# Gate and up projections by seven half-size products, with 1/rms multiplied into h

**Profiler page.** One profiled execution on the slowest core, in us unless ns is written; L12 is line 12 of the kernel. 1 busy time (PEld: TensorE's weight loads), 2 busy tenths in 40 slices (PEclk: granted clock), 3 DMA queues, 4 the chain that ended last, 5 costly groups with the idle time before them and its releaser, 6 DMA issues.

```text
span 2851.1 us, 36267 instructions; the slowest of 8 cores (2816.4 to 2851.1 us)
## 1 busy us (share of the span) xinstructions
PE 2778.9 (97%) x13337; PEld 1322.8 (46%) x13596; DVE 1034.4 (36%) x1649; ACT 548.9 (19%) x1040; POOL 139.5 (5%) x254
## 2 busy tenths in 40 slices
PE   6999999999999999999999999999999999999996
PEld 2456545544444444444444444444444444444443
DVE  4444333542221333222244653363221232222236
ACT  4300334530000111000143013461000000000012
POOL 2000000000000000000000000000000000000001
PEclk8889999999999999999999999999999999999998
DMA  9678976754444465444469345143444435444343
GB/s 229 104 129 154 202 182 168 181 102 83 75 79 80 100 127 106 86 73 76 69 164 236 63 96 152 64 90 65 83 74 79 81 63 89 74 74 77 71 73 135
DMA packets 63868, 306.96 MB, mean 108 GB/s; under 512 B 7248, under 2 KB 8400, under 8 KB 37584
## 3 DMA queue, kind: packets, MB, share of 16 engines
q0 software_dynamic: 37344, 242.53, 46.3%
q1 hardware_dynamic: 26352, 62.09, 6.9%
HBM read 492.58 MB, written 26.74 MB: 182 GB/s over the span
## 4 chain that ended last, share of the span: by engine, by line
PE 95%; DMA 3%; DVE 1%; issue 1%; POOL 0%; ACT 0%; DVEq 0%; ACTq 0%; POOLq 0%; SPq 0%
PE ps L570 58%; PE ps L760 21%; PE ps L701 4%; PE ps L591 4%; PE ps L724 3%; PE ps L521 1%; DMA wsl<-w_v 1%; PE ps L549 1%; PE ps L537 1%; DMA wsl<-w_u 1%; DVE xT L1010 1%; PE ps L497 0%; PE ps L561 0%; DMA wsl<-vwo_s 0%; PE ps L687 0%
## 5 line engine op out<-in xcount | busy, mean ns | idle before, releaser
L570 PE MATMUL ps<-hT,wsl 128*128 128x512 bf16 x6515 | 1444.5, 381 | 7.8
L570 PEld LDWEIGHTS ps<-hT,wsl 128*128 128x128 bf16 x6656 | 653.6, 98 | 793.4 <-issue 43.5
L760 PE MATMUL ps<-ym,wsl 128*128 128x512 bf16 x2759 | 606.1, 379 | 3.0
L760 PEld LDWEIGHTS ps<-ym,wsl 128*128 128x128 bf16 x2816 | 275.5, 98 | 332.7 <-issue 1.1
L957 ACT ACTIVATE sgt<-sgt 128x512 f32<-128x512 f32 x176 | 110.6, 630 | 1379.8 <-DVE sgt L1241 1379.8
L1241 DVE TENSOR_TENSOR sgt<-ps,rstd 128x512 f32<-128x512 f32 x176 | 121.8, 692 | 469.9 <-PE ps L570 464.0
L1266 DVE TENSOR_TENSOR xT<-ps,xT 128x512 f32<-128x512 f32 x192 | 132.8, 692 | 436.5 <-PE ps L760 436.5
L1252 DVE TENSOR_TENSOR ym<-ps,sgt 128x512 bf16<-128x512 f32 x176 | 121.7, 692 | 341.1 <-PE ps L570 341.1
L570 PE MATMUL ps<-ym,wsl 128*128 128x512 bf16 x1000 | 220.6, 379 | 1.3
L1002 DVE TENSOR_TENSOR sqacc<-sqacc,sq 128x512 f32<-128x512 f32 (+1 forms) x255 | 170.3, 668 | 10.0 <-ACT sq L794 5.0
L570 PEld LDWEIGHTS ps<-ym,wsl 128*128 128x128 bf16 x1024 | 100.2, 98 | 119.8
(11 more groups left out here) (114 smaller groups left out, 1024.6 us busy)
## 6 DMA issues: line engine op xcount, KB each, us to landing
wsl<-w_gate POOLq DMA_DIRECT2D x44, 1024.0 KB, 10.4
wsl<-w_up POOLq DMA_DIRECT2D x44, 1024.0 KB, 8.8
xst<-x SPq DMA_DIRECT2D x128, 256.0 KB, 5.7
wsl<-w_down POOLq DMA_DIRECT2D x32, 1024.0 KB, 7.9
wsl<-w_out POOLq DMA_DIRECT2D x16, 1024.0 KB, 10.2
y<-xT SPq DMA_DIRECT2D x32, 512.0 KB, 10.4
wsl<-w_down POOLq DMA_DIRECT2D x16, 768.0 KB, 7.0
xT<-x POOLq DMA_DIRECT2D x16, 512.0 KB, 34.4
```

Of the source, the lines that this page charges most:

```text
L570: m = pe.matmul(ps[:, b, :], lhsT=w[:, k, cc * 128:(cc + 1) * 128], rhs=src[:, k, :], start=(k == 0), stop=(k == KC - 1))
L760: m = pe.matmul(ps[:, b, :], lhsT=w[:, k * PW + cc * 128:k * PW + (cc + 1) * 128], rhs=hid[t][:, k, :], start=(k == 0), stop=(k == nf - 1))
```

**Old kernel.**

| | before |
|---|---|
| time, median of 3 runs | 2854.73 us (2853.75 to 2863.22) |
| the profiled execution's own time | 2852.62 us |
| its span on the slowest core | 2851.1 us |
| TensorE busy | 2778.9 us (97%) |
| VectorE busy | 1034.4 us (36%) |
| ScalarE busy | 548.9 us (19%) |
| GpSimd busy | 139.5 us (5%) |
| mean granted clock of TensorE, cores 0 to 7 | 0.984 to 0.996 |
| HBM read, written | 492.58 MB, 26.74 MB |

**Reference program.**

```python
D_MODEL = 2048; BATCH = 4; SEQ = 4096; D_FF = 5632

def rmsnorm(x, g):
    x32 = x.astype(jnp.float32)
    y = x32 * lax.rsqrt(jnp.mean(x32 * x32, axis=-1, keepdims=True) + EPS)
    return (y * g.astype(jnp.float32)).astype(x.dtype)

def swiglu(h, w_gate, w_up, w_down):
    return (jax.nn.silu(h @ w_gate) * (h @ w_up)) @ w_down

# parallel head groups: pooling mixer | spatial-gating mixer
h = rmsnorm(x, norm_mix_g[l])
...
x = x + jnp.concatenate([y_pool, y_sgu], axis=-1) @ w_out[l]
# memory cross-attention
...
x = x + memory_cross_attention(h, m, w_q[l], w_k[l], w_v[l], w_o[l])
# channel mixer
h = rmsnorm(x, norm_ffn_g[l])
x = x + swiglu(h, w_gate[l], w_up[l], w_down[l])
return rmsnorm(x, final_norm_g)
```

**Patch.** The 42 gate and up panels of a pass after the first two are computed by Strassen's scheme. h of both token tiles is a 2x2 block matrix (two tiles by two halves of the 16 chunks), and a panel is a 2x2 block matrix too (the two halves of the chunks by two blocks of 128 columns). Seven products of 8 matmuls each take the place of eight. Their inputs are blocks and sums of blocks: three sums of h are kept in a buffer of their own and two differences overwrite blocks of h, once a pass; five sums or differences are formed by VectorE for each panel, one panel ahead, three in a buffer of their own and two in the slot. The products of a panel are summed in three banks of PSUM, partly by accumulation onto a bank that ScalarE or VectorE has read in between, partly by VectorE. 1/rms is multiplied into h ahead of the FFN, by VectorE (7 and 13 chunks of the two tiles) and GpSimd (9 and 3), and no longer into the results. The FFN goes in groups of 8, 12, 12 and 12 blocks. The order of the attention's output panels changes so that the first tile is done earlier. The squares for the second pass's first norm are summed during the down panels of the second group. The buffers of 1/rms, of squares, of the position-mixing and pooling weights and of the bias lie in the buffer of the sums of h, and the last three are loaded again in the second pass.

```diff
-FF_GROUPS = [(0, 16), (16, 16), (32, 12)]
+FF_GROUPS = [(0, 8), (8, 12), (20, 12), (32, 12)]
...
+HALF = KC // 2
+
+SUMS_AFTER = 1
+
+PRODUCTS = (2, 5, 4, 1, 3, 7, 6)
+BANK_OF = {2: 0, 4: 0, 7: 0, 5: 1, 3: 1, 6: 1, 1: 2}
...
+BY_POOL = [list(range(7, 16)), [13, 14, 15]]
...
+PV = [[(0, 0), (1, 0), (0, 1), (2, 0), (3, 0), (1, 1), (2, 1), (3, 1)],
+      [(0, 0), (1, 0), (2, 0), (3, 0), (0, 1), (1, 1), (2, 1), (3, 1)]]
...
+def products_of(gi):
+
+    f0, nf = FF_GROUPS[gi]
+    first = 1 if gi == 0 else 0
+    return [(name, f0 // 2 + i) for i in range(first, nf // 2) for name in ("gate", "up")]
...
+        hx = sb("hx", [128, 3, HALF, T], BF16)
+        wx = sb("wx", [128, 2, 3, HALF, 128], BF16)
...
+
+        H11, H12 = hT[:, 0, 0:HALF, :], hT[:, 0, HALF:KC, :]
+        H21, H22 = hT[:, 1, 0:HALF, :], hT[:, 1, HALF:KC, :]
+        MOVING = {1: hx[:, 0, :, :], 2: hx[:, 1, :, :], 3: H11, 4: H22, 5: hx[:, 2, :, :], 6: H21, 7: H12}
+
+        def blocks(j):
+
+            w = wsl[SLOT[j]][:, :].rearrange("p (k n) -> p k n", k=KC)
+            return w[:, 0:HALF, 0:128], w[:, 0:HALF, 128:256], w[:, HALF:KC, 0:128], w[:, HALF:KC, 128:256]
+
+        def stationary(m, j, n):
+
+            b11, b12, b21, b22 = blocks(j)
+            extra = wx[:, n % 2, :, :, :]
+            return {1: extra[:, 0], 2: b11, 3: b12, 4: b21, 5: b22, 6: extra[:, 1], 7: extra[:, 2]}[m]
...
+            def normalise(p, t, c):
+
+                gp.wait_ge(*gained.at(p, t, c))
+                gp.wait_ge(*rstd_done.at("ffn", p, t))
+                gp.tensor_tensor(out=hT[:, t, c, :], in0=xst[gains[0] % 4], in1=rstd[t], op=ALU.mult
+                                 ).then_inc(*pool_normed.tick(p, t, c))
...
+                p = SLOT_OF[what].index(j)
+                if what == ("gate", 0):
+                    for c in BY_POOL[0][0:3]:
+                        normalise(p, 0, c)
...
+                for i, t in PV[p]:
...
+                            stat("ffn", p, 0)
...
+                def product(name, q, n, m):
+
+                    _, j = panel(p, name, q)
+                    r = BANK_OF[m]
+                    opens = m in (1, 2, 5)
+                    if opens:
+                        bank("made", p, name, q, r)
+                    if n == 0:
+                        if m in (3, 4):
+                            for c in range(HALF):
+                                pe.wait_ge(*h_normed(p, m - 3, (m - 3) * HALF + c))
+                        else:
+                            pe.wait_ge(*h_sums.at(p, m))
+                    if m not in (2, 5):
+                        pe.wait_ge(*prepared.at(p, n, m))
+                    if m == 4:
+                        pe.wait_ge(*act_out.at("second", p, name, q))
+                    if m == 3:
+                        pe.wait_ge(*dve_out.at("second_fifth", p, name, q))
+                    if m in (7, 6):
+                        pe.wait_ge(*(act_out if name == "gate" else dve_out).at("crossed", p, name, q, m == 6))
+                    w = stationary(m, j, p * PER_PASS + n)
+                    for k in range(HALF):
+                        mm = pe.matmul(ps[:, banks.bank["made", p, name, q, r], :], lhsT=w[:, k, :],
+                                       rhs=MOVING[m][:, k, :], start=(opens and k == 0),
+                                       stop=(k == HALF - 1 and m in (7, 6, 1)), skip_group_check=True)
+                    mm.then_inc(*summed.tick("product", p, name, q, m))
...
+                                    if name == "gate" and cc == 0:
+                                        ready = lambda k: h_normed(p, t, k)
+                                    over_chunks(w, hT[:, t], p, t, cc, ready, name, p, t, cc)
...
+                        landed(j)
+                        for m in PRODUCTS:
+                            product(name, q, n, m)
+                        close(j)
                     for i, t in (LAST_DOWN[p] if gi == LAST else PLAIN):
                         w, j = panel(p, "down", gi, i)
                         if t == 0:
@@ -756,7 +905,7 @@
                             b = bank("dn", p, gi, t, oc)
...
+                        act.wait_ge(*pool_normed.at("buffer", gains[0] - 4))
+                    act.activation(out=xst[gains[0] % 4], in_=xR[:, t, c, :], func=AF.Copy,
...
+                            nn = tail.index((t, oc))
+                            if nn == 2:
+                                rstd_of("ffn", p, 0)
+                            if 3 <= nn < 3 + len(BY_POOL[0]):
+                                gain(0, BY_POOL[0][nn - 3])
+                    if t == 0:
+                        kv(p, "pv", i)
...
+                        act.wait_ge(*summed.at("product", p, name, q, 2))
+                        if n >= 2:
+                            act.wait_ge(*dve_out.at("made", p, *PRODUCT_PANELS[n - 2], 1))
+                        act.activation(out=chain[n % 2], in_=psum("made", p, name, q, 0), func=AF.Copy
+                                       ).then_inc(*act_out.tick("second", p, name, q))
+                        if name == "up":
+                            continue
+                        act.wait_ge(*summed.at("product", p, name, q, 4))
+                        act.wait_ge(*(dve_out.at("made", p, "up", q - 1, 1) if n > 0 else dve_out.at("up", p, 1, 1)))
+                        silu(gated[2], psum("made", p, name, q, 0), "crossed", p, name, q, False)
+                        act.wait_ge(*summed.at("product", p, name, q, 3))
+                        silu(gated[1], psum("made", p, name, q, 1), "crossed", p, name, q, True)
+                        for r in range(2):
+                            act.wait_ge(*dve_out.at("made", p, name, q, r))
+                            silu(gated[3 * r], gated[3 * r], "straight", p, name, q, r)
+                    if p == 0 and gi == SUMS_AFTER:
+                        for r in range(2):
+                            act.wait_ge(*dve_out.at("made", p, *products_of(gi)[-1], r))
+                        for n in range(32, 64):
...
+                            square(xst[n % 4], T, "mix", 1, tt, c)
                         for tt in range(2):
                             rstd_of("mix", 1, tt)
                             rtok_of("mix", 1, tt)
...
+                def normalise(t, c):
+
+                    if c == 0:
+                        dve.wait_ge(*rstd_done.at("ffn", p, t))
+                    dve.scalar_tensor_tensor(out=hT[:, t, c, :], in0=xR[:, t, c, :], scalar=gv[:, G_FFN + c:G_FFN + c + 1],
+                                             in1=rstd[t], op0=ALU.mult, op1=ALU.mult).then_inc(*normed.tick(p, t, c))
+
+                def mixed(out, in0, in1, op, m):
+                    dve.tensor_tensor(out=out.rearrange("p c n -> p (c n)"), in0=in0.rearrange("p c n -> p (c n)"),
+                                      in1=in1.rearrange("p c n -> p (c n)"), op=op).then_inc(*h_sums.tick(p, m))
...
-                    if nn % 8 == 7:
-                        kv(p, "pv", nn // 8)
+                    if t == 0 and oc % 4 == 3:
+                        kv(p, "pv", oc // 4)
...
+                for c in early:
+                    normalise(0, c)
+                for c in range(KC):
+                    dve.wait_ge(*h_normed(p, 0, c))
+                mixed(hx[:, 2, :, :], H11, H12, ALU.add, 5)
+
+                def weights(n, m):
+
+                    name, q = PRODUCT_PANELS[n]
+                    js = SLOT_OF[name, q]
+                    b11, b12, b21, b22 = blocks(js[p])
+                    extra = wx[:, (p * PER_PASS + n) % 2, :, :, :]
+                    if m == 7:
+                        dve.wait_ge(*w_land[SLOT[js[p]]].at(js[p]))
+                        if n >= 2:
+                            before = PRODUCT_PANELS[n - 2]
+                            dve.wait_ge(*summed.at("panel", SLOT_OF[before][p]))
+                        ins = dve.tensor_tensor(out=extra[:, 2], in0=b21, in1=b22, op=ALU.add)
+                    elif m == 4:
+                        ins = dve.tensor_tensor(out=b21, in0=b21, in1=b11, op=ALU.subtract)
+                    elif m == 1:
+                        ins = dve.tensor_tensor(out=extra[:, 0], in0=b11, in1=b22, op=ALU.add)
+                    elif m == 6:
+                        ins = dve.tensor_tensor(out=extra[:, 1], in0=b11, in1=b12, op=ALU.add)
+                    else:
+                        ins = dve.tensor_tensor(out=b12, in0=b12, in1=b22, op=ALU.subtract)
+                    ins.then_inc(*prepared.tick(p, n, m))
+
+                def times_gated(t, cc):
+                    dve.wait_ge(*act_out.at("gate", p, t, cc))
+                    dve.wait_ge(*summed.at("up", p, t, cc))
+                    dve.tensor_tensor(out=hid[t][:, cc, :], in0=psum("up", p, t, cc), in1=gated[2 * t + cc],
+                                      op=ALU.mult).then_inc(*dve_out.tick("up", p, t, cc))
+
+                for nn, c in enumerate(by_dve[1]):
+                    normalise(1, c)
```

(131 more changed lines are left out.)

200 lines of the change are left out of this document (107 added, 93 removed).

**Effect.** New time over old: 0.9636, so faster.

| | before | after |
|---|---|---|
| time, median | 2854.93 us | 2753.08 us |
| ratio after to before | | 0.9636 (95% interval 0.9615 to 0.9656) |
| span of the slowest core | 2851.1 us (core 0) | 2748.6 us (core 2) |
| TensorE busy | 2778.9 us (97%) | 2662.9 us (97%) |
| VectorE busy | 1034.4 us (36%) | 1393.4 us (51%) |

The medians are those of ten runs each; the ratio leaves out disturbed runs, in which the cores of one die ran at a lower clock and the time was longer (up to 3406 us). The time fell by 102 us, 3.6%. It lies inside the range of 2700 to 2765 us, 33 us above the 2720 us.

The account below looks back on a forecast made before the run. The prediction took TensorE, busy 97% of the span, to bound the FFN. Its sum was 2855 - 147 (matmuls removed) + 12 (given back) = 2720 us, with a range of 2700 to 2765 us.

Parts of the forecast that it names:

- The saving: In the FFN's 84 panels: 8 of 64 matmuls fewer each, 672 in all at 0.219 us, 147 us on the path.
- VectorE fits into a panel: VectorE's work per FFN panel: at most 11.7 us of TensorE's 12.3, with sums between 0.48 and 1.23 us each.
- The strongest way to the other side: Inside each of 84 panels VectorE's chain of waits holds TensorE up 2 us or more: 168 us, 2890 us; slower had 0.03.
- 3 to 15 us of waiting per pass at the FFN's start: At the FFN's start TensorE waits while GpSimd and VectorE normalise chunks and VectorE sums h: 3 to 15 us per pass.
- everything else is off the path: Whole kernel: work other than the removed matmuls adds no time unless VectorE can't keep up.
- the term of 12 us: The amount added back in the forecast's sum, 2855 - 147 + 12 = 2720 us.
- 2 to 4 us for group changes and reloads: Group changes and reloads were estimated to cost 2 to 4 us in all.

**Why the prediction was nearly right, and which term was too small.**

The main cause of the measured outcome is the eighth product that is no longer computed: 8 of 64 matmuls fewer in each of 84 panels. A panel took 12.08 us in place of 13.81 us, and with one product of each panel run twice the kernel took 1.017 times the kernel before in place of 0.9636, a difference of 152 us against the 145 us that 84 x 1.73 us give.

- **The saving, put at 147 us by 672 matmuls of 0.219 us.** Right: 145 us. The 0.219 us came from 49 matmuls in 10.74 us; whole panels of 64 matmuls in 13.81 us show 0.216 us.
- **VectorE fits into a panel, narrowly at the upper bound.** Right, and with room. A sum of 128x1024 bf16 took 0.68 us, where the bounds were 0.48 and 1.23 us. From 800 to 850 us the chain of one core was TensorE's products without a break. The Trainium skill's page "VectorE: DVE Perf Modes", in the section on the perf-mode tier table, puts a tensor_tensor in bf16 at twice the float32 rate (1224 against 2293 ns for 2048 elements on trn2). This trace agrees: 4096 elements took 2.29 us in bf16, while about 1050 took 1.25 us in float32.
- **The strongest way to the other side, 2 us of waiting per panel for 2890 us.** It did not happen. With one product of each panel run twice, so that 64 matmuls stood in it again, the second FFN grew by 72 us, the full price, so no wait inside a panel was near the path.
- **3 to 15 us of waiting per pass at the FFN's start.** Right in size: 9.8 us in the second pass and about 11 us in the first on the cores that lost nothing later in it. But the reason was only half seen. GpSimd's time was taken from a row of 1.72 us and compared with the tail of the attention; that GpSimd slows VectorE was not in the sum. Beside GpSimd's multiplies VectorE's instructions took 1000 and 1261 ns on average in place of 745 and 684 ns. With those multiplies cut to 8 columns both rows fell back, and the second FFN was 7 us shorter, and so was the first on its two best cores; nothing waited for GpSimd itself in the changed kernel. An instruction with one operand in PSUM did not stretch (677 and 687 ns). By the Trainium skill's page "SBUF — State Buffer", section "Who interferes with whom", a VectorE instruction with two inputs in SBUF contends with a GpSimd instruction that reads SBUF; the rows agree, and in particular the one that did not stretch.
- **The step that failed: "everything else is off the path", and the term of 12 us in the sum.** The term was too small by the prediction's own estimates: 3 to 15 us in each of two passes and 2 to 4 us more make 8 to 34 us, with the middle at 21. For everything given back the slowest core measured 43 us, beyond the top of these. About 21 us are the FFN's starts. 11.7 us came ahead of the first FFN, where the change moves panels and the prediction had no term at all: six fold panels (the products of w_o with v, 1 MB each) in a row among the scores, and the attention's output panels in another order. The kernel before with these two parts alone had the stretch at 164 to 171 us, as the change has 162 to 174, against 157 or 158 us. In the changed kernel, with the folds put back at their old places alone, the wait only moved to the output panels, and the stretch took 163 to 167 us. The last 9 us came in the down panels of the second group, on three cores, the slowest among them: 32 squares of x for the next pass are added in the first half of a phase that takes 83 us without waits, x lands about four chunks per 9 or 10 us there, and VectorE takes its additions in order, so those that free PSUM banks stood behind squares that were not there yet, and TensorE waited for them (5.2 us on the slowest core). With the squares spread over the whole phase, the first FFN was 856.6 to 857.6 us on all cores. Why x comes late on some cores and not on others stays open.
- **2 to 4 us for group changes and reloads.** Little of it is seen. The stretch from the first FFN to the second pass's first output panel, with the reloads, has the same 352.4 us. The group changes lie inside the FFNs; with GpSimd's multiplies cut to 8 columns the second FFN was 1.4 to 3.2 us above its full saving, with the group changes in it.

The granted clock has a share in what was given back. After the gap at the first FFN's start it was 0.50 in a window of 5 us, where 12 matmuls took 4.84 us in place of 2.6. Of the 30.0 us that the slowest core gave back in its two FFNs, 20.7 us were idle time of TensorE; the other 9.3 us are, as far as the trace tells, matmuls at the lower clock after the gaps. That is part of what a gap costs, not a cause of its own: where the gaps went, as with the narrow multiplies and the spread squares, these microseconds went with them.

**What to carry to other kernels.**

In a stretch where TensorE has no gaps, as here, a cut of one product in eight was worth its full price, with the other engines' work per panel shorter than the panel; price such a cut from whole panels. What such a change moves to make room (loads, their order, work squeezed into another phase) has to be priced like the rest: for each moved load compare the time between two loads in a row with the time one takes to land (here TensorE had about 7 us of work for each of six panels that took 12 us to land, and waited 8 us in all), and for each squeezed phase the rate at which its data arrive. Before work is given to GpSimd, look at which VectorE instructions run beside it: here it lengthened just those on the path. And a gap of TensorE costs more than its length: count the matmuls behind it at the lower clock.

**What was not expected of the hardware.**

VectorE and GpSimd on SBUF at the same time: the sum of squares (two float32 inputs in SBUF) took up to 1.75 us beside GpSimd's multiply, which itself took 1.75 us then, and 0.68 us alone; beside VectorE's additions that read one operand from PSUM GpSimd's multiply took 1.28 us. So 0.68 and 1.28 us of work took 2.30 us together (571.59 to 573.89 us on core 5): the two came out nearly one after the other, not side by side. A stretch of 8.7 us in which TensorE was busy for 1.0 us (565.99 to 574.70 us on core 5) was followed by a window of 5 us at a granted clock of 0.50.
